# One added wait: GpSimd's sums of the third branch's first gate weights start after VectorE's last token sum

### What does this kernel compute?

```
h = RMSNorm(x);  z = h @ w_in
gates = sigmoid(z[..., o0:] + b_gate).reshape(B, S, 3, 1024)
y_na, y_f, y_mem = three branches, each @ its 512 x 1024 weight
merged = gates[:, :, 0] * y_na + gates[:, :, 1] * y_f + gates[:, :, 2] * y_mem
x = x + merged @ w_out
x = x + relu(RMSNorm(x) @ w_ff1)^2 @ w_ff2
```

### Which lines change?

One line is added to GpSimd's program. Ahead of the five weight sums of `dcp` 0, `pos` 2, GpSimd now also waits until `v_th` is 10.

More of the change, by code:

```diff
@@ L639, in gpsimd_prog @@
                 if dcp == 0:
+                    e.wait_ge(v_th, 10)
                     sum_gate_weights(0, 2, 0, 5)
```

### What did one profiled run look like?

One profiled execution on the slowest core, in us unless ns is written; L12 is line 12 of the kernel. 1 busy time (PEld: TensorE's weight loads), 2 busy tenths in 40 slices (PEclk: granted clock), 3 DMA queues, 4 the chain that ended last, 5 costly groups with the idle time before them and its releaser, 6 DMA issues.

```text
span 1081.6 us, 19582 instructions; the slowest of 8 cores (1079.1 to 1081.6 us)
## 1 busy us (share of the span) xinstructions
PE 1034.0 (96%) x5502; PEld 503.7 (47%) x5502; DVE 741.6 (69%) x1254; ACT 560.9 (52%) x1028; POOL 318.6 (29%) x407
## 2 busy tenths in 40 slices
PE   3899999999998989999999999999999999999998
PEld 2445456666544543444444444444444444444443
DVE  3577867666666776676766477577777777777777
ACT  3688889999697422333333345334444444444430
POOL 0000154450331286667673200523030404040000
PEclk9999999999999998999999999999999999999999
DMA  8685643553393413040311682204031222222007
GB/s 270 218 218 189 186 81 73 102 104 75 52 234 68 72 20 59 1 79 2 59 21 58 180 171 59 40 2 78 15 64 33 47 40 40 40 40 40 1 13 299
DMA packets 30630, 93.01 MB, mean 86 GB/s; under 512 B 2880, under 2 KB 15296, under 8 KB 24768
## 3 DMA queue, kind: packets, MB, share of 16 engines
q0 software_dynamic: 9376, 40.90, 21.6%
q1 hardware_dynamic: 21152, 50.86, 15.0%
HBM read 117.96 MB, written 12.58 MB: 121 GB/s over the span
## 4 chain that ended last, share of the span: by engine, by line
PE 85%; ACT 6%; issue 4%; DVE 3%; DMA 1%; ACTq 0%; SPq 0%; DVEq 0%
PE ps L1145 20%; PE ps L1074 16%; PE ps L987 12%; PE ps L1038 5%; PE ps L1065 5%; PE ps L801 4%; PE ps L1035 3%; PE ps L1093 3%; PE ps L767 2%; PE ps L826 2%; PE ps L996 2%; PE ps L762 2%; PE ps L839 1%; ACT arena L1274 1%; DMA arena<-w_qkv 1%
## 5 line engine op out<-in xcount | busy, mean ns | idle before, releaser
L1145 PE MATMUL ps<-arena 128*128 128x512 bf16 x1024 | 223.5, 379 | 0.0
L1727 DVE TENSOR_TENSOR arena<-ps,arena 128x512 f32<-128x512 f32 x256 | 173.3, 689 | 44.1 <-DVE arena L1727 29.2
L1074 PE MATMUL ps<-arena 128*128 128x512 bf16 x784 | 171.5, 379 | 0.0
L1145 PEld LDWEIGHTS ps<-arena 128*128 128x128 bf16 x1024 | 100.2, 98 | 120.8
L987 PE MATMUL ps<-arena 128*128 128x512 bf16 x588 | 133.0, 384 | 5.2 <-DVE arena L1626 5.2
L1074 PEld LDWEIGHTS ps<-arena 128*128 128x128 bf16 x784 | 76.7, 98 | 92.5
L1386 ACT ACTIVATE arena<-ps 128x512 f32<-128x512 f32 x28 | 16.7, 597 | 168.0 <-PE ps L1074 168.0
L622 POOL TENSOR_TENSOR arena<-arena 128x512 f32<-128x512 f32 (+1 forms) x64 | 79.2, 1267 | 53.2 <-DVE arena L1651 53.1
L987 PEld LDWEIGHTS ps<-arena 128*128 128x128 bf16 x588 | 57.9, 99 | 76.5 <-issue 8.9
L1651 DVE TENSOR_TENSOR arena<-arena,ps 128x512 f32<-128x512 f32 x96 | 65.4, 685 | 23.2 <-PE ps L1038 12.9
L604 POOL TENSOR_TENSOR arena<-arena 128x512 bf16<-128x512 bf16 x60 | 68.1, 1163 | 27.7 <-PE ps L996 18.4
(11 more groups left out here) (165 smaller groups left out, 1573.7 us busy)
## 6 DMA issues: line engine op xcount, KB each, us to landing
arena<-xT SPq DMA_DIRECT2D x20, 1024.0 KB, 10.4
arena<-w_ff POOLq DMA_DIRECT2D x16, 1024.0 KB, 8.8
y<-arena SPq DMA_DIRECT2D x15, 512.0 KB, 3.3
arena<-w_qkv SPq DMA_DIRECT2D x6, 1024.0 KB, 15.1
arena<-w_gate POOLq DMA_DIRECT2D x12, 512.0 KB, 5.9
arena<-nabias_e POOLq DMA_DIRECT2D x4, 1024.0 KB, 10.4
xscratch<-arena SPq DMA_DIRECT2D x64, 64.0 KB, 2.2
arena<-xscratch SPq DMA_DIRECT2D x2, 2048.0 KB, 28.4
```

What stands on the lines that cost most here:

```text
L1074: ins = e.matmul(bank_of(P, j)[:], lhsT=lhsT[:, k, (P % 2) * 128:(P % 2) * 128 + 128], rhs=rhs[:, k, :], start=(start and k == 0), stop=(k ...
L1145: ins = e.matmul(second_bank(i)[:], lhsT=w2s[c % 2][:, fc, d * 128:(d + 1) * 128], rhs=aTb[n % 2][:, fc, (i // 8) * 512:(i // 8) * 512 + 512],
L1727: e.tensor_tensor(out=x1[tb][:, d, :], in0=second_bank(i)[:], in1=x1[tb][:, d, :], op=ALU.add).then_inc(v_f2, 1)
```

### How long did it take before?

| | |
|---|---|
| median of 3 runs | 1085.01 us (1084.24 to 1085.65) |
| the profiled execution's own time | 1083.34 us |
| its span, slowest core (core 5) | 1081.6 us |
| spans of the eight cores | 1079.1 to 1081.6 us |
| TensorE busy | 1034.0 us, 96% |
| VectorE busy | 741.6 us, 69% |
| ScalarE busy | 560.9 us, 52% |
| GpSimd busy | 318.6 us, 29% |

### What was expected?

TensorE, busy 96%, was taken as the bound, with one 5.2 us wait in group 4. Core 5 wins 8.22 - 1.15 = 7.1 us, slowest core 0 5.9; the span falls 6.0, the median from 1085.0 to 1079.0 us, range 1077.0 to 1081.5.

### Faster or slower?

Change in run time: -0.64%.

The changed kernel takes 1077.73 us in the median of 4 runs, the kernel before, run beside it, 1084.62. The ratio is 0.9936, with a 95% interval from 0.9916 to 0.9955: faster by 4.9 to 9.1 us. The profiled execution took 1077.64 us with a span of 1075.9; before it was 1083.34 with 1081.6. Forecast were 1079.0 for the median and 1077.3 for that execution.

What follows compares the result with a forecast made beforehand.

Steps and rivals of the forecast that it cites:

- The collision: Group 4: GpSimd's weight sums hold VectorE's line 1616 for 4.73 us; with the wait, line 1626 starts 4.72 us earlier.
- The rival of another cause for most of its time: Line 1616: only one GpSimd sum's time, 1.12 us, goes; a 4.1 us stall and low clock stay; 1083.9 us, chance 0.04.
- the rule of one instruction: Line 1616: contending instructions block only until the first finishes, so at most 1.15 us is GpSimd's, 3.6 has another cause.
- where the row was interrupted, line 1616 ended early: Core 3: line 1616 took 3.72 us while seven sums took 9.78 instead of 7.81, cited against another cause.
- The clock: Group 4: without the long idling TensorE's clock stays at 1.00; twelve matmuls had taken 5.28 us instead of 2.6.
- The stall of 0.63 us at M2: Group 4: M2 starts at 403.35 but is due at 402.72, as two VectorE sums still stand between groups 3 and 4.
- M7 of group 5: TensorE in group 5: late GpSimd additions make W 0.75 us late, so M7 stalls 0.22 us.
- M2 of group 6: TensorE in group 6: T of group 5 is 2.7 us late, VectorE runs late behind it, and M2 stalls 0.30 us.
- The slowest core: Whole kernel: core 0 wins 5.9 us and becomes the slowest at 1075.6; core 5 comes to 1074.5.
- From the profiled execution to the median: Whole kernel: the median shown lies 1.7 us above the profiled execution, so 1077.3 becomes 1079.0 us.
- Slower by delay: Late GpSimd sums run slower beside VectorE's f32 work and delay everything behind; 1088.4 us at twice the time, chance 0.05.

Runs made afterwards that it cites:

- three_first: The changed kernel with three of GpSimd's five weight sums ahead of the added wait and two behind it: 1077.4 and 1076.71 us.
- writes_only: The changed kernel with six GpSimd fills that only write, ahead of the added wait: 1077.68 us (two runs).
- row_broken: The kernel before, with a branch load issued between GpSimd's fifth and sixth weight sums: 1110.69, 1110.52 and 1111.0 us, beside 1111.86 of the kernel before.
- fill: The kernel before with 24 more matmuls in group 4 ahead of M2, so TensorE works through the stall: 1081.4 us, ratio 0.9726.
- before_traced: The kernel before, no edit, run for its trace on another chip: 1111.54, 1111.82 and 1112.33 us, but 1084.72 in the profiled execution.
- late: The changed kernel with GpSimd's sums held until all six of VectorE's sums of group 4 are done: 1083.62, 1084.27 and 1084.99 us.

### Why the prediction held, and where it did not

*The collision.* Held. Line 1616 ended 1.09 us behind GpSimd's row in the trace of before, and that was taken to mean that GpSimd holds it. It takes 1.22 us now; *three_first* moves the row's end and the sum's end moves with it (1.10 us behind), and *writes_only* leaves GpSimd busy without reading and nothing is held. The rival of another cause for most of its time is refuted by these. On how long the hold lasts, the rule of one instruction in the Trainium skill, page "SBUF — State Buffer" (given above, ahead of the rivals), differs from the measurement, and the measurement decides: 4.7 us, which is the rest of the third sum, in whose middle line 1616 was asked, and four whole sums behind it (four alone would be 4.5), and 5.3 in *row_broken*. Part of my reasoning fell with it: "where the row was interrupted, line 1616 ended early". An interruption by a load issue did nothing; a landing that came late for the next sum did.

*The clock.* Held: 1.00 from 400 to 600 us on all eight cores. That it is a cost of its own is confirmed by *fill*, 1.3 to 2.9 us by core; on core 5 the prediction had 2.6 to 3.04.

*The stall of 0.63 us at M2.* Held, 0.63 by the group's length.

*M7 of group 5.* Mis-sized: forecast 0.22, measured 0.33. GpSimd's sums began 0.07 us later after the group's start than reckoned (3.50 for 3.43), and from the first addition's end to W it took 0.23 instead of 0.12 to 0.2 (411.40 + 1.29 to 412.92; 1.29 is one addition's time).

*M2 of group 6.* This step failed: a stall of 0.30 was forecast and there is none. T came when forecast, 2.7 us late (17.44 us behind the start of group 4, as 416.7 was of 399.27). Four small things add up behind it. From T to the first product the prediction took 2.60 us out of an undisturbed group, where U comes 0.80 us behind T (422.40 for 421.60). When T is late, what U needs is ready: the four sums follow each other every 0.6 us, 2.40 in all. The four products take 2.39 for 2.46. The forecast's own sum was rounded up, 416.7 + 2.6 + 2.46 is 421.76 and not 421.9, which alone is 0.14 of the 0.30. And group 6 itself starts 0.11 us later, by the longer stall at M7. So V starts at 421.23, 0.24 us ahead of where it would stall M2 (418.94 + 16 x 0.216 - 0.93 = 421.47). In group 6 T is late again, by 2.2 us, and the delay was gone by group 7, as forecast: T comes 4.63 us after that group's start, undisturbed.

*The slowest core.* Wrong in the name: core 0 came to 1074.2 us and core 7 was last, at 1075.9, against a forecast of 1075.6 for core 0. When a core enters group 4 differs by 3.4 us between the cores before and by 2.1 now, and from one execution to the next; core 7 entered last now, at 400.41. Group 4 had cost 5.78 to 8.22 us too much on the eight cores, and groups 4 and 5 together now cost some 0.95 on all, 6.2 saved in the mean. The slowest span fell by 5.7, forecast 6.0. That this is so near is partly luck: the cores entered group 4 0.64 us later in the mean than in the trace of before (399.31 for 398.67), which lies ahead of anything the change does there, and which core is last was not foreseen.

*From the profiled execution to the median.* The largest error in size. The execution's own time was forecast at 1077.3 and is 1077.64, but I then added 1.7 us because the shown median of before lay so far above its profiled execution. After the change it lies 0.1 above. Before's runs spread over 2.1 us (1083.53 to 1085.65), and its profiled one was below them all. So 1077.7 for 1079.0 comes from this term, and not from the kernel's stages.

*Slower by delay.* The rival did not come, since the sums kept their 1.12 us, but *late* bears its price out: a stall of 4.84 us at M7 with a low clock behind it takes the whole gain, where the prediction had put that at some 4 us more.

### What carries over to other kernels?

When a VectorE instruction with two SBUF inputs takes several times what its twin takes, look at which GpSimd row ends 1.1 us before it does; it is enough to keep GpSimd from reading SBUF for the 2.3 us that VectorE needs, and to take the pause no longer than that. Price a stall of TensorE with the low clock behind it, which was 1.3 to 2.9 us on top of 5.2 here. And when an engine is made late, recompute its next steps without their old waits.

### What was unexpected of the hardware?

- A granted clock of 0.81, neither of the two levels, on pairs of cores, for some 160 us, nearly always behind a stall of 5.2 to 5.8 us, and back at 1.00 for the next stage: 27 us on a kernel of 1085. On three of four chips it decided the median of the kernel before. The Trainium skill, page "TensorE: Matmul & The Clock Gate", Part 1, tells of a third state of 13/16 for a whole die once three of its cores run dense matmuls. The number agrees (0.81); the extent does not, since in *row_broken* cores 0 and 1 had it and 2 and 3 of the same die ran at 1.00, all four dense, and all eight cores had run dense at 1.00 ahead of the stall.
- GpSimd's hold on VectorE outlasts a pause of 0.57 us in which GpSimd issues a load, but ends where the weights of the next sum land less than 0.27 us ahead of the end of the sum before, or later.
- VectorE then holds GpSimd in its turn: on core 5 of *before_traced* the sixth sum took 2.12 us instead of 1.12, and the whole row 9.78 instead of 7.81.
